# A mixture-of-experts stage rebuilt: tokens in the array and weights streaming, instead of weights in the array

## The chip, the cores and the metric

One core of one Trainium2 chip runs the whole layer in one launch. The metric is the device time of that launch in microseconds. Names: TensorE is PE (PEld its weight loads), VectorE DVE, ScalarE ACT, GpSimd POOL, and SyncE SP, which here only issues DMAs.

## The reference, cut to what matters

A decoder layer on 1024 tokens of width 1024: two kinds of attention, an output projection, a mixture of experts, a norm. The change is in the mixture of experts. Each token takes 4 of 32 experts; for each expert `e` and its tokens `xt[tok]`:

```python
hcat = xt[tok] @ w1[e] + b1[e]                    # 1024 -> 2048
a = jnp.minimum(hcat[:, :D_FF], SWIGLU_LIMIT)
up = jnp.clip(hcat[:, D_FF:], -SWIGLU_LIMIT, SWIGLU_LIMIT)
glu = a * jax.nn.sigmoid(SWIGLU_ALPHA * a)
y = (((up + 1.0) * glu) @ w2[e] + b2[e]) * g[:, None]   # 1024 -> 1024
```

The `y` rows are added into the output by token. All of it is float32. The weights are 8 MiB (w1) and 4 MiB (w2) per expert, 12.58 MB in bytes, 402.7 MB for all 32.

## The kernel before, in words

The stages run one after another: `constants`, `project`, `compress`, `mla`, `nsa`, `route`, `experts`, `final`. `route` writes the residual to `acc`, the normed rows to `hn` (both in DRAM) and a table of work items: one item for each expert, and a further one for each 192 tokens (`CAP`) beyond the first. `experts` loops over the items.

In an item, POOL gathers the token rows from `hn` (L1663, L1665; `idx_next`), PE turns them into `xT` (L1711, L1712), and the up product (L1736) loads 128x128 blocks of `w1` into the array and streams the tokens, N of them, through. N is the item's count rounded up to 8, from 128 to 192: PE branches into one of nine copies of the loop (`choose`). Each float32 matmul stands in the trace as two records. DVE clips and multiplies (L1960 to L1969), ACT computes the sigmoid (L1826). The down product (L1758) does the same with `w2`; ACT adds the bias (L1834, L1835), PE turns the result back (L1723, L1724), ACT and DVE scale it with the gate (L1819, L1949), and POOL scatters it into `acc` with an adding DMA (L1677, L1679).

`w1` lives in eight chunks of 1 MB in SBUF, `w2` in four. SP loads the chunks of item n+1 as PE finishes those of item n (L1577, L1583): the waits on `up_done` and `down_done` set the order. A chunk of `w1` is read from DRAM in runs of 128 floats, 512 bytes, since 128 columns of the row-major matrix are wanted; `w2` in runs of 256. `pick` (L1701) and `addresses` (L1872 to L1885) work out the next item's token rows with one-hot products; `prepare` (L1861) builds the one-hots.

In `route` (L1335) and `project` (L450, L652) the kernel already computes products in another way: each float32 operand is split into two rounded float32r parts, `hi` (ACT, L1402, L559) and `lo` (DVE, the difference, L1476, L652), and three products hi·hi, hi·lo, lo·hi are summed, with the tokens in the array and 512 weight columns streaming.

Of the kernel before, what the change touches and what calls it, by code (L numbers as in the profile page):

```python
# [23 lines left out]
F32 = mybir.dt.float32  # L24
F32R = mybir.dt.float32r
BF16 = mybir.dt.bfloat16
I32 = mybir.dt.int32
# [31 lines left out]
CAP = 192  # L59
VARIANTS = tuple(range(P, CAP + 1, 8))  # L60
MORE = (SEQ - 1) // CAP
EXTRA = SEQ * TOPK // CAP + 1
# [3 lines left out]
FC = 8  # L66
FIRST = 2
DC = 4
# [10 lines left out]


def stored(x):

    return x.rearrange("p (h j f) -> p h j f", h=2, f=P)


def natural(x):

    return x.rearrange("p (j h f) -> p h j f", h=2, f=P)


def place_of(k):

    return (k % 2) * (D // 2) + (k // 2) * P
# [89 lines left out]
def constants(nc, C, F, a):  # L183
    with ExitStack() as ctx:
        M = Mem(nc, ctx, C["sems"])
        rows = M.sb("rows", [19, P])
        rows_b1 = M.sb("rows_b1", [P, 4, P])
        rows_b2 = M.sb("rows_b2", [P, 2, P])
# [9 lines left out]
        it_i = M.sb("it_i", [P, CAP], I32)  # L198
        pS = [M.ps(f"pc{i}", [P, 4, P]) for i in range(4)]
        ld_rows, ld_b, ld_pos, ld_posc = M.sem("c_rows"), M.sem("c_b"), M.sem("c_pos"), M.sem("c_posc")  # L200
# [5 lines left out]
        def _(sp):  # L206
            for r0, name, n in ((0, "attn_norm", 8), (8, "mla_q_norm", 2), (10, "mla_kv_norm", 1),
# [6 lines left out]
            sp.dma_start(rows_b1[:], a["moe_b1"].rearrange("l (g e) (m p) -> (l e m) g p", g=4, p=P)  # L214
                         ).then_inc(ld_b, 16)
            sp.dma_start(rows_b2[:], a["moe_b2"].rearrange("l (g e) (m p) -> (l e m) g p", g=2, p=P)
                         ).then_inc(ld_b, 16)
            F.load_products(sp)
            F.load_positions(sp)
            sp.wait_ge(ld_b, 32)  # L220
# [39 lines left out]
        @block.tensor  # L260
        def _(pe):
            pe.wait_ge(masks, 10)
            pe.wait_ge(ld_rows, 64)
            pe.wait_ge(own, 1)
            nc.tensor.transpose(pS[0][:, 0, 0:19], rows[:], C["ident"][0:19, 0:19])
            nc.tensor.transpose(pS[0][:, 1, 0:NT], pos_r[:], C["ident"][0:NT, 0:NT]).then_inc(tr, 1)
            pe.wait_ge(ld_b, 32)
            for g in range(4):
                nc.tensor.transpose(pS[1][:, g, :], rows_b1[:, g, :], C["ident"][:])
            for g in range(2):  # L270
                last = nc.tensor.transpose(pS[2][:, g, :], rows_b2[:, g, :], C["ident"][:])
            last.then_inc(tr, 1)

        @block.vector
        def _(dve):
# [8 lines left out]
            S.mark(nc.vector.tensor_copy(C["vec"][:], pS[0][:, 0, 0:19]))  # L284
            S.mark(nc.vector.tensor_copy(posp[:, 0:NT], pS[0][:, 1, 0:NT]))
# [4 lines left out]
            dve.wait_ge(tr, 2)  # L290
# [1835 lines left out]
```

## Time and profile before

| what | value |
|---|---|
| runs, device time | 2897.82, 2909.98, 2913.34 us, median 2909.98 |
| profiled execution, span from first to last instruction | 2904.4 us |
| profiled execution's own time outside the span | not on the page; the span is 5.6 us under the median of the runs |
| busy in the span: PE, PEld, DVE, ACT, POOL | 2460.9, 2167.7, 1215.0, 736.5, 263.8 us |
| mean granted TensorE clock | 0.930 |
| moved by DMA | 501.56 MB, of it 435.81 MB by SP's queue |

A busy share is an average over stages: the experts stage is 1861 us of the span, and has to be read by itself. A line of the trace's groups is read as: source line, engine, instruction, output<-inputs, shapes, count, busy us, mean ns of one, and the idle time before with what ended it.

### The profile page before, as it was taken

How to read it: one execution, taken by the hardware profiler on the slowest of the kernel's cores; microseconds unless marked ns; L12 is line 12 of the kernel's file. 1: busy time of each engine (PE TensorE's matmuls, PEld its weight loads, DVE VectorE, ACT ScalarE, POOL GpSimd, SP SyncE). 2: the span in 40 equal slices, each digit the busy share in tenths (PEclk: the TensorE clock that was granted, in tenths of full speed). 3: DMA queues.
4: the chain of work that ended last, by engine and by line, in shares of the span. 5: the costliest groups of instructions: out<-in, count | busy, mean ns of one | idle time of the engine just before them, and what ended most of it. 6: DMA issues, size and time to landing. Idle time of an engine off the chain costs nothing. (4 is left out here: it accounts for less than half of the span.)

```text
span 2904.4 us, 51862 instructions
## 1 busy us (share of the span) xinstructions
PE 2460.9 (85%) x17961; PEld 2167.7 (75%) x17962; DVE 1215.0 (42%) x4009; ACT 736.5 (25%) x2092; POOL 263.8 (9%) x261
## 2 busy tenths in 40 slices
PE   7996887998989478998788788899899996878894
PEld 4664554554568478998788788898899896878894
DVE  3326655776764533343233333343343432223343
ACT  3322444555541111212111112112112111111122
POOL 3110000000022100010010000010011000000010
PEclk9998998999999689999899899899999998989997
DMA  3010000000035588999787899799799995687994
GB/s 133 22 37 10 5 5 15 1 1 2 1 117 175 164 232 237 306 296 284 197 212 205 215 240 306 204 289 291 202 288 306 256 255 148 183 216 203 242 263 146
DMA packets 700955, 501.56 MB, mean 173 GB/s; under 512 B 15171, under 2 KB 674942, under 8 KB 700734
## 3 DMA queue, kind: packets, MB, share of 16 engines
q1 hardware_dynamic: 680958, 435.81, 54.7%
q0 software_dynamic: 16896, 51.91, 7.5%
q10 hardware_dynamic: 2880, 10.49, 0.9%
q8 instruction: 188, 3.08, 0.5%
q14 instruction: 33, 0.27, 0.0%
HBM read 457.52 MB, written 40.63 MB: 172 GB/s over the span
## 5 line engine op out<-in xcount | busy, mean ns | idle before, releaser
L1736 PE MATMUL e_pH<-e_xT,w 128*128 128x128 f32 (+5 forms) x8192 | 1039.9, 291 | 237.0 <-issue 236.5
L1736 PEld LDWEIGHTS e_pH<-e_xT,w 128*128 128x128 f32 x8192 | 1024.2, 198 | 243.6 <-issue 243.6
L1758 PE MATMUL e_pY<-e_hT,w 128*128 128x128 f32 (+5 forms) x4096 | 513.5, 283 | 12.8 <-DMA e_x<-hn,e_idxn 12.7
L1758 PEld LDWEIGHTS e_pY<-e_hT,w 128*128 128x128 f32 x4096 | 497.8, 191 | 15.7 <-DMA e_x<-hn,e_idxn 9.2
L1960 DVE TENSOR_SCALAR e_g<-e_pH,e_b 128x192 f32<-128x192 f32 x256 | 106.6, 416 | 754.1 <-PE e_pH L1736 753.6
L1826 ACT ACTIVATE e_sg<-e_g 128x192 f32<-128x192 f32 x256 | 92.9, 363 | 1120.2 <-DVEq L1963 1120.2
L1834 ACT ACTIVATE e_yT<-e_pY,e_b 128x128 f32<-128x128 f32 x256 | 94.0, 367 | 383.7 <-PE e_pY L1758 383.7
L877 PE MATMUL n_pS<-n_k,n_q 96*128 96x512 f32 (+3 forms) x384 | 151.6, 501 | 25.0 <-ACT n_q L1192 14.6
L1677 POOL DMA_INDIRECT acc<-e_y,e_idx x33 | 53.5, 1620 | 1250.9 <-DVE e_y L1950 1250.9
L979 ACT ACTIVATE n_probs<-n_pS,n_negmax 128x640 f32<-128x640 f32 (+5 forms) x192 | 108.8, 572 | 28.0 <-DVE n_negmax L1010 27.2
L1891 DVE COPY e_xT<-e_pX 128x256 f32<-128x256 f32 x66 | 28.0, 425 | 209.1 <-PE e_pX L1712 209.1
L877 PEld LDWEIGHTS n_pS<-n_k,n_q 96*128 96x128 f32 x384 | 63.2, 199 | 65.7 <-issue 42.2
L1010 DVE TENSOR_REDUCE n_negmax<-n_pS 128x1 f32<-128x640 f32 (+5 forms) x192 | 98.1, 538 | 17.5 <-PE n_pS L882 15.7
L1961 DVE TENSOR_SCALAR e_up<-e_pH,e_b 128x192 f32<-128x192 f32 x256 | 104.4, 408 | 0.0
L440 PE MATMUL pJ<-w_in,uT 128*128 128x416 f32 (+1 forms) x256 | 104.4, 562 | 0.0
L1967 DVE TENSOR_TENSOR e_g<-e_g,e_sg 128x192 f32<-128x192 f32 x256 | 91.7, 358 | 19.2
L900 PE MATMUL n_pT<-ident,n_probs 128*128 128x128 f32 (+1 forms) x592 | 90.9, 281 | 9.4 <-ACT n_probsT L952 9.4
L1969 DVE TENSOR_TENSOR e_hT<-e_g,e_up 128x192 f32<-128x192 f32 x256 | 91.6, 358 | 8.9
L877 PE MATMUL m_pS<-m_qkT 96*128 96x512 f32 (+3 forms) x192 | 85.3, 561 | 5.9 <-issue 3.3
L1949 DVE TENSOR_SCALAR e_y<-e_pX,e_gate 128x256 f32<-128x256 f32 x65 | 31.3, 481 | 132.3 <-PE e_pX L1724 132.3
L1335 PE MATMUL r_pM<-r_parts,r_mixh 128*128 128x512 f32 x256 | 81.8, 401 | 5.6 <-DVE r_parts L1476 5.6
L900 PEld LDWEIGHTS n_pT<-ident,n_probs 128*128 128x128 f32 (+1 forms) x592 | 61.7, 139 | 30.8 <-ACT n_probsT L952 16.7
(349 smaller groups left out, 2912.9 us busy)
## 6 DMA issues: line engine op xcount, KB each, us to landing
w<-in_moe_w SPq DMA_DIRECT2D x512, 512.0 KB, 8.3
w<-in_moe_w SPq DMA_DIRECT2D x128, 1024.0 KB, 8.6
x_t<-in_x SPq DMA_DIRECT2D x8, 512.0 KB, 3.6
w<-in_w_out SPq DMA_DIRECT2D x8, 512.0 KB, 5.4
r_x<-in_x SPq DMA_DIRECT2D x8, 512.0 KB, 4.8
acc<-r_h ACTq DMA_DIRECT2D x8, 512.0 KB, 5.5
hn<-r_hn ACTq DMA_DIRECT2D x8, 512.0 KB, 4.1
f_h<-acc SPq DMA_DIRECT2D x8, 512.0 KB, 8.1
```

The costliest lines, as they stand in the source:

```text
L440: last = nc.tensor.matmul(pJ[i][:, 0:c1 - c0], uT[:, k, :], w_in[i][:, k, :], start=(k == 0), stop=(k == KT - 1))
L877: nc.tensor.matmul(pS[:, c0:c1], q, self.keys(u, u.k0 * P + c0, u.k0 * P + c1), start=True, stop=not (diag or far))
L900: last = nc.tensor.transpose(self.pT[seq % 2][0:rows, k, :], self.probs[:, n % RING, col:col + rows], self.C["ident"][:])
L979: last = nc.scalar.activation(self.probs[:, n % RING, c0:c1], self.pS[n % 2][:, c0:c1], ACT.Exp, bias=self.negmax[:, n % RING, k:k + 1], a ...
L1010: last = nc.vector.tensor_reduce(self.negmax[:, s % RING, k:k + 1], self.pS[s % 2][:, c0:c1], AX_X, ALU.max, negate=True)
L1736: last = nc.tensor.matmul(pH[c % 2][:, two, 0:N], W.w1[c][:, k, two, :], xT[:, k, 0:N], start=(k == 0), stop=(k == KT - 1))
L1758: last = nc.tensor.matmul(pY[c % 2][:, m, 0:N], W.w2[c][:, k, m * P:(m + 1) * P], hT[:, k, 0:N], start=(k, m) == steps[0], stop=(k, m) == ...
L1826: nc.scalar.activation(sg[:, c % 2], g1[:, c % 2], ACT.Sigmoid, scale=ALPHA).then_inc(sg_ready, 1)
L1834: nc.scalar.activation(yT0[:, k, :], pY[c % 2][:, m, 0:P], ACT.Identity, bias=b2[:, k:k + 1])
L1960: S.mark(V.tensor_scalar(g1[:, c % 2], pH[c % 2][:, 0, 0:CAP], b1[:, c:c + 1], LIMIT, ALU.add, ALU.min))
L1961: V.tensor_scalar(up[:, c % 2], pH[c % 2][:, 1, 0:CAP], b1[:, FC + c:FC + c + 1], LIMIT, ALU.add, ALU.min).then_inc(h_read, 1)
L1967: S.mark(V.tensor_tensor(g2[:, c % 2], g1[:, c % 2], sg[:, c % 2], ALU.mult))
```

## The change

Each item is now computed with the tokens as stationary operand: 128 tokens in the array, weights streaming in 512-column matmuls into PSUM (`pU`, four banks, and `pD`, two). Weights come in twelve units of 1 MB per item, eight of `w1` (128 full rows) and four of `w2` (2x128 rows), into six `raw` rooms. ACT rounds each unit into `hi`, DVE computes `lo` (four rooms each), and PE does three products for each block. Biases are added by a one-hot matmul from a bf16 table of three parts that POOL builds at the start. `CAP` becomes 160: tokens beyond 128 (up to 32, the "rest") go through plain float32 matmuls on `raw`, in four groups of 32 output partitions, each group a quarter of the columns. PE does up(n), then down(n-1), and between the units the small transposes, which share one PSUM bank `pT`: each fill of the bank waits until the one before is emptied (`filled`, `emptied`). Gather and scatter of the second part work on quarters of rows. The layout of rows by halves (`stored`, `natural`) is dropped in `route` and `final`.

```diff
-CAP = 192
+CAP = 160
...
-DC = 4
+GROUPS = P // REST
+QUARTER = D // GROUPS
+UP, DOWN = KT, 4
+UNITS = UP + DOWN
+RAW, SPLIT = 6, 4
...
+    def load_up(self, sp, r, k, e=0):
+        w1 = self.a["moe_w1"].rearrange("l e (k p) c -> k (l e) p c", p=P)
+        sp.dma_start(self.raw[r][:], w1[k, bass.ds(e, 1)].rearrange("a p c -> (a p) c")).then_inc(self.loaded[r], 16)
+
+    def load_down(self, sp, r, k, e):
+        w2 = self.a["moe_w2"].rearrange("l e (k two p) d -> k (l e) p two d", p=P, two=2)
+        sp.dma_start(self.raw[r][:].rearrange("p (two d) -> p two d", two=2),
+                     w2[k, bass.ds(e, 1)].rearrange("a p two d -> (a p) two d")).then_inc(self.loaded[r], 16)
...
+            def free(q):
+                sp.wait_ge(lo_ready, q - RAW + 1)
+                sp.wait_ge(tail_done, q - RAW + 1)
...
             with sp.Fori(1, last) as n:
-                W.load(sp, n, expert(sp, n))
+                for p in range(UNITS):
+                    free(number(n, p))
+                    if p == 0:
+                        e = expert(sp, n)
+                    if p == UP:
+                        e = expert(sp, n - 1)
+                    if p < UP:
+                        W.load_up(sp, slot(p), p, e)
+                    else:
+                        W.load_down(sp, slot(p), p - UP, e)
...
+            pool.tensor_copy(bias_b[0:BIAS_ROWS], bias_f[:]).then_inc(b_split, 1)
...
+            pool.tensor_tensor(bias_f[:], bias_f[:], bias_b[0:BIAS_ROWS], ALU.subtract).then_inc(b_split, 1)
...
+            pool.wait_ge(bias_ready, 1)
+            gather(1)
+            with pool.Fori(1, last) as n:
+                gather(n + 1)
+                scatter(n - 1)
...
+            def turn(of, c0, n, f):
+                pe.wait_ge(emptied, f)
+                for j in range(n):
+                    last = T.transpose(pT[:, j, :], of[:, c0 + j * P:c0 + (j + 1) * P], C["ident"][:])
+                last.then_inc(filled, 1)
...
+            def products(q, sl, out, banks, xs, steps, first, frees_raw):
+                a_hi, a_lo = xs
+                pe.wait_ge(hi_ready, q + 1)
+                for a in (a_hi, a_lo):
+                    for k, c0 in steps:
+                        for b in range(banks):
+                            last = T.matmul(bank(out, b), a[:, k, :], hi[sl][:, c0 + 512 * b:c0 + 512 * b + 512],
+                                            start=first and a is a_hi and (k, c0) == steps[0], stop=False)
+                pe.wait_ge(lo_ready, q + 1)
+                for k, c0 in steps:
+                    for b in range(banks):
+                        before, last = last, T.matmul(bank(out, b), a_hi[:, k, :],
+                                                      lo[sl][:, c0 + 512 * b:c0 + 512 * b + 512],
+                                                      start=False, stop=False)
+                if frees_raw:
+                    before.then_inc(tail_done, 2)
+                last.then_inc(main_done, 1)
+
...
+            def rest_up(k, r):
+                for j in range(GROUPS):
+                    c = slice(QUARTER * j, QUARTER * j + QUARTER)
+                    last = T.matmul(pR[REST * j:REST * j + REST], xt[:, k % 2, REST * (k // 2):REST * (k // 2) + REST],
+                                    raw[r][:].rearrange("p (two c) -> p two c", two=2)[:, :, c],
+                                    start=(k == 0), stop=False)
...
+            def rest_down(k, r):
+                for j in range(GROUPS):
+                    c0 = D * (k % 2) + QUARTER * j
+                    last = T.matmul(pR[REST * j:REST * j + REST, 0], ht[:, k % 2, REST * (k // 2):REST * (k // 2) + REST],
+                                    raw[r][:, c0:c0 + QUARTER], start=(k == 0), stop=False)
...
+            def up(n, rest, between, start=False):
+                for p in range(UP):
+                    q, sl = (p, p % SPLIT) if start else (number(n, p), p % SPLIT)
+                    if p == 0:
+                        pe.wait_ge(emptied, 2 if start else fill_x(n) + 1)
...
+                    products(q, sl, pU, 4, (x_hi, x_lo), [(p, 0)], p == 0, p % 2 and not rest)
+                    between(p)
+                    if p % 2 and rest:
+                        if p == 1 and not start:
+                            pe.wait_ge(rest_read, n)
+                            pe.wait_ge(y_read, n)
...
+                        for k in (p - 1, p):
+                            last = rest_up(k, k % RAW if start else slot(k))
+                        last.then_inc(tail_done, 2)
+                pe.wait_ge(sel_ready, 1 if start else n + 1)
...
+                if start:
+                    pe.wait_ge(bias_ready, 1)
+                for b in range(4):
+                    last = T.matmul(bank(pU, b), sel_u[:], bank(bias_b, b), start=False, stop=True)
...
+                last.then_inc(up_done, 1)
...
+            def down(n, p0, rest, between):
+
+                for i in range(DOWN):
+                    p = p0 + i
+                    if i == 0:
+                        pe.wait_ge(y_read, n)
+                        pe.wait_ge(emptied, fill_h(n) + (3 if p0 else 2))
+                    products(number(n, p), p % SPLIT, pD, 2, (h_hi, h_lo), [(2 * i, 0), (2 * i + 1, D)], i == 0,
+                             i % 2 and not rest)
+                    between(i)
+                    if i % 2 and rest:
...
+            with pe.Fori(1, last) as n:
+                def between_up(p):
+                    if p == 0:
+                        pick(n + 1, fill_pick(n))
+                    if p == 3:
+                        pe.wait_ge(h_ready, n)
+                    if 3 <= p < 6:
+                        turn_h(p - 3, fill_h(n))
+
+                def between_down(i):
+                    if i < 3:
+                        turn_x(n + 1, i, fill_x(n + 1))
+                by_size(n, lambda rest: up(n, rest, between_up))
+                by_size(n - 1, lambda rest: down(n, UP, rest, between_down))
...
+            def part_hi(q, r, sl, n_loads):
+                act.wait_ge(W.loaded[r], 16 * n_loads)
+                if q is not None:
+                    act.wait_ge(main_done, q - SPLIT + 1)
+                nc.scalar.copy(hi[sl][:], raw[r][:]).then_inc(hi_ready, 1)
...
+            with act.Fori(1, last) as n:
+                for p in range(UNITS):
+                    unit(n, p)
+                    if p == 0:
+                        turned_hi(x_hi, 0, fill_x(n))
+                        sigmoid(n)
+                    if p == 1:
+                        turned_rest(xt, fill_x(n) + 1)
+                    if p == 2:
+                        turned_hi(x_hi, 1, fill_x(n) + 2)
+                    if p == 3:
+                        results(n)
+                    if p == 7:
+                        turned_hi(h_hi, 0, fill_h(n))
+                    if p == 8:
+                        turned_rest(ht, fill_h(n) + 1)
+                    if p == 9:
+                        turned_hi(h_hi, 1, fill_h(n) + 2)
...
+            def part_lo(q, r, sl, reused=True):
+                dve.wait_ge(hi_ready, q + 1)
+                if reused:
+                    dve.wait_ge(main_done, q - SPLIT + 1)
+                V.tensor_tensor(lo[sl][:], raw[r][:], hi[sl][:].bitcast(F32), ALU.subtract).then_inc(lo_ready, 1)
...
+            def turned_lo(to_lo, to_hi, half, f, turns):
+                V.tensor_tensor(to_lo[:, c], pT[:], to_hi[:, c].bitcast(F32), ALU.subtract).then_inc(emptied, 1)
...
+            with dve.Fori(1, last) as n:
+                S = Steps(own, (n - 1) * OWN + n0)
+                for p in range(UNITS):
+                    part_lo(number(n, p), slot(p), p % SPLIT)
+                    if p == 0:
+                        clipped()
+                        turned_lo(x_lo, x_hi, 0, fill_x(n), TURNS * n - 2)
+                    if p == 1:
+                        dve.wait_ge(sg_ready, n)
+                        S.mark(V.tensor_tensor(sg[:], g[:], sg[:], ALU.mult))
+                    if p == 2:
+                        S.wait(dve)
+                        V.scalar_tensor_tensor(u[:], u[:], 1.0, sg[:], ALU.add, ALU.mult).then_inc(h_ready, 1)
+                        turned_lo(x_lo, x_hi, 1, fill_x(n) + 2, TURNS * n - 1)
+                    if p == 4:
+                        addresses(n + 1, S, fill_pick(n))
+                    if p == 5:
+                        select(sel_u, n)
+                        select(sel_d, n - 1).then_inc(sel_ready, 1)
+                    if p == 6:
+                        prepare(n + 2, range(0, NT // 2))
+                    if p == 7:
+                        turned_lo(h_lo, h_hi, 0, fill_h(n), TURNS * n)
+                    if p == 8:
+                        prepare(n + 2, range(NT // 2, NT))
+                    if p == 9:
+                        turned_lo(h_lo, h_hi, 1, fill_h(n) + 2, TURNS * n + 1)
+                    if p == 10:
+                        current(n)
+                    if p == 11:
+                        linear(n)
```

In this diff `number(n, p)` counts the units, 12 an item; `slot(p)` is the raw room; ACT's `turned_hi`, `turned_rest` copy `pT` out; `linear` clips the gate half (and the rest) from PSUM, `clipped` the other; `TURNS`, `fill_x`, `fill_pick`, `fill_h` number the seven fills of `pT` in an item.

## Rows read from the trace of the kernel before

**Rows 1.** Windows of the experts stage: from:to, length, busy us and count by engine, clock

```profile
core 0: us, PE busy (x) PEld busy (x) DVE busy (x) ACT busy (x) POOL busy (x), PEclk, DMA share, GB/s
1000.00:1500.00 500.00, 442.13 (x3816) 439.10 (x3816) 181.41 (x630) 94.05 (x304) 46.73 (x36) 0.94 0.98 259
...
2500.00:2861.00 361.00, 304.80 (x2544) 303.11 (x2544) 120.82 (x420) 64.50 (x208) 31.19 (x24) 0.92 0.77 205
```

**Rows 2.** Waits, who waited for whom: us in total, times, longest us

```profile
PE e_pH L1736 <- issue: 236.5, 21, 24.2
```

**Rows 3.** The DMA queue SP's own waits

```profile
SPq L1579 <- PE e_pH L1736: 554.8, 118, 30.1
```

**Rows 4.** Groups by line and shape: names, shapes, count, busy us, mean ns, idle before

```profile
L1736 PE MATMUL e_pH<-e_xT,w 128*128 128x128 f32 x4096 | 479.4, 280 | 61.9 <-issue 61.6
...
L1736 PE MATMUL e_pH<-e_xT,w 128*128 128x184 f32 x256 | 42.8, 331 | 24.2 <-issue 24.2
L918 PE MATMUL n_pO<-n_probsT,n_v 128*64 128x512 f32 x144 | 34.3, 601 | 0.0
```

**Rows 5.** Order of time, PE in the stage before: start us, us, engine, line, instruction

```profile
893.48 0.39 PE L1335 MATMUL r_pM<-r_parts,r_mixl 128*128 128x512 f32 x1
...
896.90 0.39 PE L1335 MATMUL r_pM<-r_parts,r_mixl 128*128 128x512 f32 x1
...
900.93 1.09 PE L1347 MATMUL r_pX<-ident,r_hn 128*128 128x128 f32 x8 [0.24 <-DVE r_hn L1445]
```

**Rows 6.** Order of time, PE at products into the two halves of the output partitions

```profile
710.28 1.03 PE L922 MATMUL n_pO<-n_cmpT,n_vc 128*64 128x512 f32 x4
```

**Rows 7.** Groups by line and shape, ScalarE and VectorE

```profile
L559 ACT CAST w_hi<-rawT 128x2048 fp32r<-128x2048 f32 x2 | 3.7, 1893 | 0.0
...
L652 DVE TENSOR_TENSOR w_lo<-rawT,w_hi 128x2048 fp32r<-128x2048 f32 x2 | 4.5, 2288 | 0.3 <-ACT w_hi L559 0.3
L1949 DVE TENSOR_SCALAR e_y<-e_pX,e_gate 128x256 f32<-128x256 f32 x65 | 31.3, 481 | 132.3 <-PE e_pX L1724 132.3
L1432 DVE TENSOR_TENSOR r_h<-r_pM,r_x 128x512 f32<-128x512 f32 x16 | 11.1, 692 | 43.3 <-PE r_pM L1335 43.3
L1861 DVE TENSOR_SCALAR e_onehot<-e_slots,e_place 128x256 bf16<-128x256 f32 x264 | 72.3, 349 | 0.0
L1881 DVE TENSOR_TENSOR e_tmp<-e_tmp 128x2 f32<-128x2 f32 x33 | 5.3, 161 | 0.0
```

**Rows 8.** Windows, columns as in rows 1: at the start, and at two stalls of PE

```profile
10.00:20.00 10.00, 0.00 (x0) 0.00 (x0) 2.95 (x8) 1.71 (x3) 0.00 (x0) 1.00 1.06 383
2347.00:2350.00 3.00, 0.00 (x0) 0.00 (x0) 0.00 (x0) 2.16 (x6) 0.00 (x0) 1.00 0.85 256
2350.00:2357.00 7.00, 4.54 (x17) 4.55 (x18) 0.00 (x0) 0.35 (x1) 0.00 (x0) 0.52 0.26 84
1483.00:1491.00 8.00, 7.05 (x63) 7.08 (x64) 0.80 (x3) 2.00 (x9) 0.00 (x0) 1.00 1.16 282
```

**Rows 9.** DMA issues: KB each, median us from issue to landing

```profile
x_t<-in_x SPq DMA_DIRECT2D x8, 512.0 KB, 3.6
...
e_x<-hn,e_idxn POOLq DMA_INDIRECT x66, 7.0
```

**Rows 10.** Order of time, GpSimd beside VectorE in the stage before

```profile
835.49 0.61 POOL L1300 CAST r_mixh<-mixT 128x512 fp32r<-128x512 f32 x1 [168.32 <-POOLq L1137]
837.61 1.49 POOL L1300 CAST r_mixh<-mixT 128x512 fp32r<-128x512 f32 x1
```

**Rows 11.** Order of time, the first matmul and the end of the experts stage

```profile
1000.46 3.76 PE L1736 MATMUL e_pH<-e_xT,w 128*128 128x136 f32 x15 [8.81 <-issue]
...
2867.83 1.62 POOL L1677 DMA_INDIRECT acc<-e_y,e_idx  x1 [28.91 <-DVE e_y L1950]
...
2879.09 0.36 SPq L2014 DMA_DIRECT2D f_g<-in_final_norm  x1
```

**Rows 12.** Order of time, PE around one stall of the experts stage

```profile
2352.46 3.83 PE L1736 MATMUL e_pH<-e_xT,w 128*128 128x160 f32 x13 [5.50 <-issue]
```

More of the change, by code:

```diff
@@ L75 @@
 PI_IN = 3.1415925
[L81 to L93, printed above, removed]
 class Steps:
@@ L264, in _ @@
             pe.wait_ge(own, 1)
[L265 to L272, printed above, removed]
+            nc.tensor.transpose(pS[:, 0, 0:19], rows[:], C["ident"][0:19, 0:19])
+            nc.tensor.transpose(pS[:, 1, 0:NT], pos_r[:], C["ident"][0:NT, 0:NT]).then_inc(tr, 1)
         @block.vector
@@ L1659, in _ @@
+            for p in range(DOWN):
+                free(number(last, p))
+                if p == 0:
+                    e = expert(sp, last - 1)
+                W.load_down(sp, slot(p), p, e)
         @block.gpsimd
@@ new lines, in by_size, with between_first @@
+            def by_size(n, run):
+                left = pe.value_load(one(W.tab[0:1, bass.ds(n, 1), 1:2]), min_val=-SEQ * 64, max_val=SEQ)
+                with pe.If(left <= P):
+                    run(False)
+                with pe.Else():
+                    run(True)
+            last = n_items(pe)
+            pick(0, 0, True)
+            for part in range(3):
+                turn_x(0, part, 1)
+            def between_first(p):
+                if p == 0:
+                    pick(1, 4)
@@ new lines, in _ @@
+            for p in range(DOWN):
+                unit(last, p)
+                if p == 0:
+                    turned_hi(x_hi, 0, fill_x(last))
+                    sigmoid(last)
+                if p == 1:
+                    turned_rest(xt, fill_x(last) + 1)
+                if p == 2:
+                    turned_hi(x_hi, 1, fill_x(last) + 2)
+                if p == 3:
+                    results(last)
+            turned_hi(h_hi, 0, fill_h(last) - 1)
+            turned_rest(ht, fill_h(last))
@@ L1847, in _ @@
+            turned_hi(h_hi, 1, fill_h(last) + 1)
+            results(last + 1)
         @block.vector
@@ L1991, in _ @@
-            results(last, 3)
-            assert S.n == OWN, S.n
+            last = n_items(dve)
+            prepare(1, range(NT))
+            for q in range(UP):
+                part_lo(q, q % RAW, q % SPLIT, q >= SPLIT)
+                if q == 3:
+                    turned_lo(x_lo, x_hi, 0, 1, 0)
+                    turned_lo(x_lo, x_hi, 1, 3, 1)
+                if q == 4:
+                    addresses(1, S, 4)
+                if q == 5:
+                    select(sel_u, 0).then_inc(sel_ready, 1)
+                if q == 6:
+                    prepare(2, range(NT))
@@ new lines, in _ @@
+            assert S.n == OWN, S.n
+            S = Steps(own, (last - 1) * OWN + n0)
+            for p in range(DOWN):
+                part_lo(number(last, p), slot(p), p % SPLIT)
+                if p == 0:
+                    clipped()
+                    turned_lo(x_lo, x_hi, 0, fill_x(last), TURNS * last - 2)
+                if p == 1:
+                    dve.wait_ge(sg_ready, last)
+                    S.mark(V.tensor_tensor(sg[:], g[:], sg[:], ALU.mult))
+                if p == 2:
+                    S.wait(dve)
+                    V.scalar_tensor_tensor(u[:], u[:], 1.0, sg[:], ALU.add, ALU.mult).then_inc(h_ready, 1)
+                    turned_lo(x_lo, x_hi, 1, fill_x(last) + 2, TURNS * last - 1)
```

555 lines of the change are left out of this document (240 added, 315 removed).

## The prediction

> **What bounds the kernel now.** I read the order of time first, to find the stage. The first expert matmul starts at 1000.5 us and the last scatter at 2867.8 us [rows 11]: 32 items in about 1861 us (to the last down product at 2861), 58.1 us each. Then the windows of this stage [rows 1]. In the first 500 us the DMA engines are busy 98% while moving 259 GB/s, and PE 442 of 500 us; in the last 361 us the DMA share is 77% and PE 84%. DVE and ACT are busy 36% and 19%. So weights and PE bound the stage together, which the waits confirm from both sides: PE stands 236.5 us before L1736 for nothing the profile names, that is for weights [rows 2], and the queue that issues them waits 554.8 us for PE to give chunks back [rows 3]. What the change can win is the 58.1 us of an item; the 1000 us ahead and the tail behind stay.
>
> The groups by shape give the items [rows 4]. A float32 matmul leaves two records, an item 256 of them at L1736: 4096 with N = 128 are 16 items of at most 128 tokens; 256 with N = 184 are one item; the four shapes between hold the other 15. With CAP at 160 the item of 184 splits: 33 items, 17 without rest, 16 with.
>
> **The parts of an item, by engine.** PE: 15 matmuls of 512 float32r columns start between 893.48 and 896.90 us, 0.228 us each [rows 5], at full clock. A unit has twelve: 2.74 us; twelve units 32.8. Eight transposes take 1.09 us in all [rows 5], so four about 0.45; five fills of four or two with x and h make 2.2, the pick 0.55, six bias matmuls 1.4. Sum 37 us without rest; before, PE was busy 0.88 of 58 us [rows 1], 51 us an item.
> The rest: four groups of 32 output partitions. The trace has products into two halves: four records of 512 columns fit in 1.03 us [rows 6], and a lone one lasts 0.60 [rows 4], so they ran in two pairs, 0.43 us apart; in a row they would take 1.9. If four groups run abreast as two did, a pair of up units costs 4 steps, 1.7 us, with the change of shape 2.0; a down pair the same. Up 8 us, down 4. Bounds: 0 if they vanish in stalls, and 28 + 14 us if they run one by one. I take abreast, the nearest row.
> The rows show two groups abreast and no more. The Trainium skill, "TensorEngine Tiling (Array Packing)", Tiling Modes, has four column tiles of 128x32 that work in parallel, and says that changing the mode drains the engine. By the page's four tiles a pair costs what I take; by no more than the two of the rows, 3.7 us, and rival 2 below. No run here shows four.
> ACT: 12 casts of 2048 columns at 1.89 [rows 7], 22.7; with copies, sigmoid and results about 30 us. Not the bound.
> DVE: 12 differences of 2048 columns at 2.29 [rows 7], 27.5. From PSUM 256 columns take 0.48 and 512 columns with two inputs 0.69 [rows 7]: about 1.1 ns a column. So `linear` 2.0, `clipped` 1.3, four `turned_lo` 2.8; two passes over 1280 columns 1.5 each; one-hots 8 x 0.26 plus their set-up 2.8; some 14 small ones at 0.15 [rows 7] 2.2. Sum 42 us.
> DMA: 12.58 MB plus gather and scatter. In long runs the queues moved 383 GB/s [rows 8]: 33 us, with the gather's and scatter's share 37. A lone 1 MB unit: 512 KB landed in 3.6 us [rows 9], the other half adds 1.4 at 383 GB/s: 5.0 us; a second one behind it 2.75 more.
> No engine alone reaches 58 us. The largest sums are DVE 42 and, with rest, PE 49. If that decided, the stage would shrink by a quarter.
>
> **What lies in a row.** It does not decide, since the engines are tied closely. Raw rooms come back in pairs (`tail_done`), six rooms in all; `lo` has four; `pT` is one bank, and each of its fills waits for DVE. Two places hold PE. After unit p=9, `turn_x(1)` waits for `turned_lo` of p=0 of the next round, behind DVE's units 10, 11, `linear`, 0 and `clipped`. After unit p=4, `turn_h(1)` waits for `turned_lo` of p=7. Call the ends of these two waits B and A, and walk the round; N is without rest, R with.
> From A to B. PE frees the pair 4,5: 0.2 + 2.7 = 2.9 (R: + turn 0.5 + rest 2.0 = 5.4). Units 10, 11 land at 7.9, 10.6 (R 10.4, 13.1). ACT casts 11 by 12.5 (R 15.0), DVE splits it by 14.8 (17.3), `linear` 16.8 (19.3). Unit 0 of the next round waits for pair 6,7 and for SP's read of the expert number, 1.5: cast at 17.3 (21.3), split 19.6 (23.6), `clipped` 20.9, `turned_lo` 21.6 (25.6).
> From B to A. PE frees pair 8,9 with two units and turns at 6.1 (with a down rest 10.1). Unit 4 lands 11.1, cast 13.0, split 15.3. Then DVE alone: addresses 1.7, unit 5 2.3, selects 0.5, unit 6 2.3, one-hots 1.4, unit 7 2.3, `turned_lo` 0.7: 26.5. With down rest all comes 4.0 later: 30.5. With an up rest in units 0,1 the pair that feeds unit 6 is late: 28.2; with both 32.3.
> Half the items have a rest, so the means are 23.6 and 29.4: 53.0 us a round. Successive DVE instructions overlap by 0.08 us (eight of 0.349 [rows 7] come at 0.26): -1.0, 52.0.
> PE stands in each round some 6 us before B and 3 to 5 us before A. After a stall of 5.5 us [rows 12] the granted clock was 0.52 from 2350 to 2357 us, some 4.6 us beyond the end of the stall; from 1483 to 1491, where PE pauses under 1 us, it stayed 1.00 [rows 8]. Here the matmuls after the stall are in the chain, at 1.2 in place of 2.4 GHz for about 4.2 us: 2.1 us lost for each stall above 5 us, 1.5 such stalls a round: +3.1. Bounds: 0 and 5.
> A round: 55.1 us.
>
> **Beside and around.** The gather of the next item (issue 2.0, landing 7.0 [rows 9]) starts once the scatter (2867.8 to 2879.1, 11.3 us [rows 11]) is through, and is there some 9 us before PE turns it: nothing. `route` and `final`: contiguous rows in place of halves, under 3 us in all, taken as 0; the bias rows' transposes leave `constants`, which lay beside other work. The start gets longer: POOL splits 3072 columns of bias by four casts and two differences. A cast of 512 took 0.61 us alone and 1.49 beside DVE [rows 10], so by columns 30 to 60 us, say 45; only then comes gather(1), 9 us. The first loop round starts at about 1050 us, with item 0's up product inside that time. Then 32 rounds, 1763. Behind them the last h turns (2 + 4.5), down 12, results 1.6, scatter 11.3: 31. `final` stays 25.3 (2879.1 to 2904.4).
> Sum: 1050 + 1763 + 31 + 25 = 2869 us of span, against 2904.4. The median of the runs is 5.6 us above that span: 2875; I say 2870, 1.4% faster. The kernel before would be met at a round of 56.2.
>
> **The rivals.**
> 1. The clock stays up, or the chain is shorter by some us (units land sooner, a `lo` room is free earlier). For it: stalls before A of 3 us, whose like is not in the rows; against: every long one there lowered the clock. A round of 49 to 52: 2675 to 2770, middle 2740.
> 2. The groups of the rest go two abreast, not four. Place: `rest_up`, `rest_down`, in 16 items. Price: a pair 1.7 us more, up 7, down 3.5, and in the chain at both waits: on average 5 us a round: 60, 2870 + 160 = 3030. It decides as soon as a pair costs PE over 2.4 us in place of 2.0, since a round has only 1.1 us to give. For it: two abreast is all the trace shows; against: nothing in the rows limits the second.
> 3. Weights land later. Beside gather, scatter and the second unit of a pair, 1 MB may take 6.5 us in place of 5.0, as the queues gave 259 GB/s in this stage [rows 1], there in 512-byte runs. Both chains have one landing: +3 us, a round of 58: 2965. That also would leave the gain to the wait and not to the work.
> 4. The ties don't bind and DVE's sum decides: 44 us a round with some loss, 2515. Against it: PE cannot turn before DVE is three units ahead, and the rooms of those units come from PE.
>
> **How the numbers follow.** Chances: forecast 0.50 (its own range 2780 to 2950, a round of 52.3 to 57.6), rival 1 0.20, rival 2 0.12, rival 3 0.12, rival 4 0.06. Under 0.5%, about 15 us, no change can be told. Faster: 0.31 of the forecast, all of rivals 1 and 4: 0.57. Same: 0.07 of the forecast, 0.01 of rival 3: 0.08. Slower: 0.35. The range, 2690 to 3000, leaves out rival 4, most of rival 2 and the edges of the rest.
>
> **What would show it.** Rounds by the starts of p=0's matmuls: 55 us, some 49 without rest at full clock. PE idle twice a round, before a transpose, released by DVE's `turned_lo`, 3 to 6 us. The clock below 1 in one or two stretches a round. DVE busy about 76%, DMA share 0.6 to 0.7. `rest_up` matmuls starting four at a time, 0.43 us a step; 0.86 or 1.7 makes rival 2. Units landing 5 us after issue; 6.5 makes rival 3. The forecast is wrong in kind if PE's idle is not before the turns, or if DVE has no gaps.

## The result and the profile after

The changed kernel takes 3044.1 us (median of four runs, 3036.7 to 3050.7) against 2903.9 us (2895.4 to 2913.3): 1.048 times as long, 95% interval 1.045 to 1.051. The profiled execution has a span of 3035.0 us. The forecast said 2870, faster, with a range up to 3000; the kernel is slower, and lies above the range. A and B are, as in the prediction, the ends of PE's two waits in a round, and a round runs from one B to the next; rounds differ by whether the items in them have a rest.

The page of the kernel after, the busy time and the granted clock in forty slices:

```profile
PE 2418.2 (80%) x12693; PEld 1672.3 (55%) x12694; DVE 1899.0 (63%) x3313; ACT 1404.3 (46%) x1758; POOL 434.4 (14%) x266
...
PEclk9998998999997698889889989889888998988896
```

Windows of the experts stage, beside [rows 1]: from:to, length, busy us and count by engine, granted clock, DMA share, GB/s:

```profile
1100.00:1500.00 400.00, 316.24 (x1644) 228.85 (x1644) 270.75 (x322) 209.53 (x159) 65.68 (x27) 0.89 0.67 239
2000.00:2500.00 500.00, 395.42 (x1988) 287.26 (x1987) 344.20 (x408) 266.54 (x200) 87.65 (x36) 0.89 0.68 241
```

No engine is full: PE 79%, DVE 68%, ACT 52%, the DMA share 0.67 where it was 0.98. The bound of before, weights and PE together, is gone, and no engine has taken its place, only waiting. The waits say for whom (us in total, times, longest), where [rows 2, 3] had PE waiting for weights and their queue for PE:

```profile
DVE e_lo L1937 <- ACT e_hi L1859: 626.3, 234, 8.1
ACT e_hi L1859 <- DMA raw<-in_moe_w: 589.5, 239, 8.5
PE e_pT L1711 <- DVE e_xlo L1943: 232.5, 35, 34.6
...
PE e_pT L1711 <- DVE e_hlo L1943: 190.1, 33, 7.9
ACT e_hi L1859 <- PE e_pU L1734: 144.5, 38, 6.0
ACT e_hi L1859 <- PE e_pD L1734: 76.1, 32, 4.7
```

and the DMA queue's own, the largest two:

```profile
SPq L1622 <- PE e_pR L1744: 575.5, 64, 61.1
SPq L1622 <- PE e_pU L1734: 470.7, 68, 14.6
```

Put end to end, these waits are the forecast's ring: PE before the turns waits for DVE, DVE for ACT's cast, the cast for a landing, the landing for a room that PE gives back. One wait B in order of time (start us, us, engine, line, instruction; in brackets the idle time before and who ended it):

```profile
1287.42 1.08 PE L1734 MATMUL e_pD<-e_lo,e_hhi 128*128 128x512 f32 x4
1294.61 0.69 PE L1711 MATMUL e_pT<-ident,e_x 128*128 128x128 f32 x2 [6.10 <-DVE e_xlo L1943]
1294.95 2.06 PE L1729 MATMUL e_pD<-e_hi,e_hhi 128*128 128x512 f32 x4
1296.80 1.75 PE L1729 MATMUL e_pD<-e_hi,e_hlo 128*128 128x512 f32 x4
1298.39 1.10 PE L1734 MATMUL e_pD<-e_lo,e_hhi 128*128 128x512 f32 x4
```

Behind the stall of 6.1 us four products take 2.06 us where four at full clock take 1.08. The clock is at 1.2 GHz there and again behind wait A, as the windows of both show (columns as above):

```profile
1294.00:1299.00 5.00, 4.39 (x13) 3.60 (x14) 4.17 (x3) 1.63 (x2) 0.00 (x0) 0.58 0.20 84
1267.00:1271.00 4.00, 0.04 (x1) 0.05 (x1) 4.00 (x8) 2.93 (x3) 3.69 (x2) 0.57 1.03 421
1271.00:1277.00 6.00, 6.00 (x23) 4.92 (x24) 3.15 (x5) 1.63 (x2) 0.16 (x1) 0.72 0.23 40
```

From the starts of the `sg` product (L2079), 1069.9 to 2961.4 us, 32 rounds take 59.1 us each. The end of DVE's `turned_lo` marks A and B in every round. By what the round holds, its first one left out, the means are these; the walk is the forecast's, without its terms for the clock (+3.1) and for overlap (-1.0):

| rest in up / in the down before | rounds | B to A, walk | B to A | A to B, walk | A to B | round |
|---|---|---|---|---|---|---|
| no / no | 8 | 26.5 | 31.2 | 21.6 | 23.6 | 54.9 |
| no / yes | 9 | 30.5 | 35.5 | 21.6 | 24.0 | 59.5 |
| yes / no | 8 | 28.2 | 31.6 | 25.6 | 28.0 | 59.6 |
| yes / yes | 6 | 32.3 | 36.1 | 25.6 | 28.5 | 64.6 |

Between the kinds the differences came out near the walk, within 0.9 us, but for one: from B to A an up rest adds 0.4 us where the walk has 1.7. All are late by 2.0 to 2.9 us from A to B, and by 3.4 to 5.0 from B to A. Why the second is more stands in the order of time at units 6 and 7, SP's queue, then POOL, then ACT:

```profile
1254.61 0.98 SPq L1529 DMA_DIRECT2D raw<-in_moe_w  x2
...
1252.15 2.68 POOL L1656 DMA_INDIRECT acc<-e_y,e_idx  x1 [38.32 <-ACT e_y L1882]
1255.13 3.45 POOL L1658 DMA_INDIRECT acc<-e_y,e_idx  x1 [0.30 <-issue]
...
1262.56 1.90 ACT L1859 CAST e_hi<-raw 128x2048 fp32r<-128x2048 f32 x1 [5.29 <-DMA raw<-in_moe_w]
1265.65 1.90 ACT L1859 CAST e_hi<-raw 128x2048 fp32r<-128x2048 f32 x1 [1.19 <-DMA raw<-in_moe_w]
```

Two units asked for at 1254.6, while the scatter runs, are cast from 1262.6 on, 8.0 us later. Over all rounds, from the queue's start to the landing, the first unit of a pair takes 4.8 us at p = 0, 2 and 4 and 5.0 at p = 10, and the second, asked for 0.6 us later, 6.6 to 6.8; unit 6 takes 7.3 and unit 7 9.8, and unit 8, asked for behind it, 6.6 (medians).

### The profile page after: what moved, and what is told of

Read it like the earlier page. It is cut to its first block and busy times, and to the rows that moved or that the text cites. A ratio compares the mean times of both kernels' runs of the same rounds, so it can differ in the third digit from the quotient of the medians.

```text
span 3035.0 us, 40183 instructions
## 1 busy us (share of the span) xinstructions
PE 2418.2 (80%) x12693; PEld 1672.3 (55%) x12694; DVE 1899.0 (63%) x3313; ACT 1404.3 (46%) x1758; POOL 434.4 (14%) x266
## 5 line engine op out<-in xcount | busy, mean ns | idle before, releaser
L1937 DVE TENSOR_TENSOR e_lo<-raw,e_hi 128x2048 fp32r<-128x2048 f32 x396 | 906.4, 2290 | 637.1 <-ACT e_hi L1859 626.3
L1859 ACT CAST e_hi<-raw 128x2048 fp32r<-128x2048 f32 x396 | 752.5, 1901 | 823.8 <-DMA raw<-in_moe_w 589.5
L1729 PE MATMUL e_pU<-e_hi,e_xhi 128*128 128x512 f32 x1056 | 334.3, 442 | 2.1 <-DVE e_xlo L1943 1.7
L1729 PE MATMUL e_pU<-e_hi,e_xlo 128*128 128x512 f32 x1056 | 305.2, 414 | 0.0
L1734 PE MATMUL e_pU<-e_lo,e_xhi 128*128 128x512 f32 x1056 | 292.7, 400 | 0.0
L1729 PEld LDWEIGHTS e_pU<-e_hi,e_xhi 128*128 128x128 f32 x1056 | 203.3, 206 | 80.5 <-issue 23.5
L1729 PEld LDWEIGHTS e_pU<-e_hi,e_xlo 128*128 128x128 f32 x1056 | 215.7, 204 | 51.1
L1734 PEld LDWEIGHTS e_pU<-e_lo,e_xhi 128*128 128x128 f32 x1056 | 205.5, 195 | 46.6
L1711 PE MATMUL e_pT<-ident,e_u 128*128 128x128 f32 x330 | 62.8, 310 | 193.2 <-DVE e_hlo L1943 190.1
L1729 PE MATMUL e_pD<-e_hi,e_hhi 128*128 128x512 f32 x528 | 174.9, 458 | 1.5 <-DVE e_hlo L1943 1.5
L1729 PE MATMUL e_pD<-e_hi,e_hlo 128*128 128x512 f32 x528 | 153.8, 416 | 0.0
```

Of the source, the lines that this page charges most:

```text
L1711: last = T.transpose(pT[:, j, :], of[:, c0 + j * P:c0 + (j + 1) * P], C["ident"][:])
L1729: last = T.matmul(bank(out, b), a[:, k, :], hi[sl][:, c0 + 512 * b:c0 + 512 * b + 512], start=first and a is a_hi and (k, c0) == steps[0], ...
L1734: before, last = last, T.matmul(bank(out, b), a_hi[:, k, :], lo[sl][:, c0 + 512 * b:c0 + 512 * b + 512], start=False, stop=False)
L1859: nc.scalar.copy(hi[sl][:], raw[r][:]).then_inc(hi_ready, 1)
L1937: V.tensor_tensor(lo[sl][:], raw[r][:], hi[sl][:].bitcast(F32), ALU.subtract).then_inc(lo_ready, 1)
```

## The experiments

Theory: the round is the ring walked in the forecast, and it lost its gain to two things inside it, the landing beside the scatter and the clock behind each stall. Rivals: the engines' own sums decide; only the clock; only the landings. Each edit is to the kernel after the change. Times are medians beside the kernel before on the same chip, at 2897.8 to 2903.1 us.

**Rooms returned one by one.**

```diff
-                    before.then_inc(tail_done, 2)
+                    before.then_inc(tail_done, 1)
...
-                    products(q, sl, pU, 4, (x_hi, x_lo), [(p, 0)], p == 0, p % 2 and not rest)
+                    products(q, sl, pU, 4, (x_hi, x_lo), [(p, 0)], p == 0, not rest)
...
-                        for k in (p - 1, p):
+                        for k in ((0, 1) if p == 1 else (p,)):
...
```

> The change ends at 3044 us, a round of 59.1 us. Edit: raw rooms come back one by one (each unit adds 1 to tail_done; with a rest the first two units still together, the others after their own rest products), nothing else. T1, the tied chain decides (rooms in pairs, one landing in each chain, the turns behind DVE): the chain behind each stall starts one unit, 2.7 us, earlier at both waits, a round 4 to 5 us shorter without rest, less with it (the smaller rest steps change the shape of the array twice as often): about 55.5, 2900 to 2940 us. T2, engines' own sums decide (DVE 42, PE with rest 49 us plus clock): no change, 3030 to 3060. T3, late landings decide by themselves: rooms asked for singly land sooner too, 2900 as in T1, but with landings at 5 us.

Measured: 2895.3 us, ratio 0.998 (0.996 to 1.000), 54.6 us a round; by kind, in the order of the table, 48.1, 52.6, 58.5, 61.3. PE's waits before the turns:

```profile
PE e_pT L1711 <- DVE e_xlo L1943: 143.6, 35, 34.4
PE e_pT L1711 <- DVE e_hlo L1943: 120.8, 33, 5.7
```

One counter, raised by one in place of two, with the rest products done unit by unit to match (the first two units still as a pair), gives back 149 us, more than the whole loss of 140 and 5 more than expected. The engines' sums were not the bound. This run alone does not say how much of the gain is the room and how much the landing: a unit asked for singly also lands sooner (median 4.9 us against 6.6 for all units, 5.2 against 7.3 for unit 6). The next run and the one without scatter part the two.

**Rooms returned at once where there is no rest.**

```diff
+                            if frees:
+                                last.then_inc(tail_done, frees)
+                                frees = 0
...
+                    products(q, sl, pU, 4, (x_hi, x_lo), [(p, 0)], p == 0, UP if p == 0 and not rest else 0)
```

> Edit: where an item has no rest, PE never reads the raw rooms, and its first product of up (or down) hands all eight (or four) back at once; the room is then held by DVE's difference alone. With a rest all stays as in the change (pairs). T1: in rounds without rest neither stall has a landing in its chain any more, DVE's own sum (42 us) or a little more is left: 43 to 48 us in place of 54.6; rounds with both rests stay at 64.5, mixed ones lie between; mean about 54, 2860 to 2910 us. T2, the sums decide: no change, 3030 to 3060. T3, late landings by collision with scatter and gather: no-rest rounds lose the 2 to 3 us of the late pair only, 2980 to 3010.

Measured: 2915.1 us, ratio 1.005 (1.003 to 1.007), 55.4 us a round; by kind 46.1, 53.5, 60.4, 64.5. The kind without rest fell by 8.8 us, though here units take longer to land (median 7.6 us), and the one with both stayed to 0.1. The time is 5 us above what was expected: of the mixed kinds the one with a down rest fell by 6.0, the one with an up rest rose by 0.8. So in rounds without rest the return of the rooms closed the ring: 8.8 us is more than a late landing alone could give back.

**The clock held through the stalls.**

```diff
+            def keep(out, count):
+                for _ in range(count):
+                    T.matmul(bank(out, 0), zero[:], bank(bias_b, 0), start=False, stop=False)
...
+                    if p == 4:
+                        keep(pU, 20)
...
+                    if i == 1:
+                        keep(pD, 24)
```

> Edit: ahead of the two turns that stall, PE multiplies a tile of zeros with bias columns into the bank it is adding up in (adds nothing): 20 products of 512 columns (4.6 us) before the turn of h after unit 4, 24 (5.5 us) before the turn of x after unit 9. If the clock is lost by the stall (price 2 to 3 us each, two a round), the granted clock stays near 1 through the stage and a round is 3 to 5 us shorter: 2890 to 2950 us. If the clock's loss is hidden, because DVE is late anyway: 3030 to 3060. If the products only push PE later where a stall is shorter than 4.6 us: slower than 3060.

Here `zero` is a tile of zeros, so the products add nothing; the 20 stand before the turn of h, the 24 before the turn of x. Measured: 2952.4 us, ratio 1.018 (1.015 to 1.022), 2 us above what was expected, 56.6 us a round; the windows of the stage:

```profile
1100.00:1500.00 400.00, 377.39 (x2022) 256.19 (x2021) 284.49 (x337) 217.88 (x164) 71.97 (x28) 0.99 0.70 253
2000.00:2500.00 500.00, 478.81 (x2554) 319.75 (x2553) 351.42 (x415) 270.07 (x205) 88.20 (x34) 0.98 0.68 245
```

PE does 10 us of useless work a round and the round is 2.5 us shorter: the clock's loss was in the chain. Where the up part has no rest, a stall of 3.2 to 3.4 us (means) stays before A, and there the clock still falls.

**No scatter.** Left out are both scatters of an item into `acc` and POOL's waits for them, so the output lacks the experts' part.

> Edit: the two scatters of each item into acc are left out (the output is then not the sum); their descriptors, their traffic and POOL's waits for them go. If the scatter's collision is what makes the units behind it land at 7.7 in place of 5.2 us, the median landing falls from 6.6 to about 5.3 and a round loses 2.5 to 3 us: 2945 to 2965 us of time, the tail's 11 us included. If the landings are late for another reason (the pairs' own second unit): landings stay at 6.6, and only the tail goes, 3025 to 3040.

Measured: 2962.5 us, ratio 1.021 (1.017 to 1.026), 57.0 us a round, 2.1 less. The wait before A falls from 190.1 to 120.8 us in all, the one before B stays, which names the chain that the scatter touched:

```profile
PE e_pT L1705 <- DVE e_xlo L1937: 232.7, 35, 34.7
...
PE e_pT L1705 <- DVE e_hlo L1937: 120.8, 33, 4.8
```

And in order of time at the same place, SP's queue and ACT, the units asked for at 1250.0 are cast from 1254.8 on:

```profile
1249.96 0.98 SPq L1529 DMA_DIRECT2D raw<-in_moe_w  x2
...
1254.82 1.91 ACT L1853 CAST e_hi<-raw 128x2048 fp32r<-128x2048 f32 x1 [2.20 <-DMA raw<-in_moe_w]
```

That is 4.9 us in place of 8.0; over all rounds unit 6 lands after 4.8 us in place of 7.3, unit 7 after 6.6 in place of 9.8 (medians). Whether the scatter's traffic or something else of it delays the loads is not separated. One thing expected was wrong: the median landing on the page stayed at 6.5 us. It is that of a pair, the first unit at 4.8 and the second at 6.6; it never said that a lone unit lands late.

**Both at once.** No scatter, and the 20 + 24 products of zeros.

> Edit to the change as it is: the scatters left out and the 20 + 24 products of zeros in, both at once, to see whether the two terms that the forecast lacked account for its miss. If they are separate terms: a round loses 2.5 (clock) and 2.1 us (landing) or somewhat more, since the stall before the turn of h is then short enough to be covered whole: 59.1 to 54.0-54.5, 2860 to 2885 us; a round without rest at 50 (the forecast's walk at full clock gives 47 to 48). If they overlap, the clock's loss being hidden behind the late landing: 55.5 and more, 2900 or above.

Measured: 2868.1 us, ratio 0.987 (0.983 to 0.992), 54.1 us a round; by kind 48.4, 52.8, 56.3, 60.6. The window of the stage shows the clock whole:

```profile
1100.00:1500.00 400.00, 391.81 (x2144) 264.34 (x2146) 295.53 (x347) 229.42 (x173) 32.23 (x14) 1.00 0.65 247
```

In the kind without rest B to A is 26.5 us and A to B 22.0; the walk has 26.5 and 21.6. Alone the two edits take 2.7 and 2.0 us off this kind, together 6.5: with the landing in time the stall before A is short enough for the 20 products to cover it, as the wait shows.

```profile
1148.91 4.49 PE L1753 MATMUL e_pU<-e_biasb,e_zero 128*128 128x512 bf16 x20
1153.69 0.44 PE L1706 MATMUL e_pT<-ident,e_u 128*128 128x128 f32 x2 [0.29 <-DVE e_hlo L1946]
```

So in a round without rest 2.7 us are the landing, and with the landing in time the clock is worth 3.8. The order matters: with the clock taken first it is 2.0 and then 4.5, since the late landing leaves a stall that the 20 products don't cover. In rounds with an up rest the products of zeros reach beyond the wait (PE does not idle before A), and this kernel can't be set against the walk there.

**The bias rows off POOL.** ACT makes the four casts, DVE the two differences after its first turns.

```diff
+            act.wait_ge(b_split, 1)
+            nc.scalar.copy(bias_b[0:BIAS_ROWS], bias_f[:]).then_inc(b_split, 1)
...
+                    dve.wait_ge(b_split, 2)
+                    V.tensor_tensor(bias_f[:], bias_f[:], bias_b[0:BIAS_ROWS], ALU.subtract).then_inc(b_split, 1)
...
```

> Edit to the change as it is: the split of the bias rows (four casts, two differences of 3072 columns) leaves POOL, where it took 25 us beside DVE's table and one-hots; ACT makes the casts and DVE the differences, after its first turned_lo. T1: DVE was slowed by POOL from 989 to 1014 us (eight one-hots 10.5 us in place of 2.2, single small operations 2.7 and 5.0 us), and stood on the path of the first turn of x: the loop starts 12 to 18 us sooner, rounds stay at 59.1: 3026 to 3034 us. Rival, item 0's weights and the gather decide the start, or the moved work costs as much where it now lies: no change, 3038 to 3050.

Measured: 3025.4 us, ratio 1.043 (1.039 to 1.046). The loop's first `sg` product comes at 1049.9 in place of 1069.9 us, and the median of the runs falls by 18.7. In the profiled executions a round takes 59.5 in place of 59.1. That is 11 us in all, less than the 14 us between the runs of the kernel after the change, whose profiled execution was its shortest run where this one's was its longest, so it is not shown to be an effect of the edit. DVE in order of time, the kernel after the change:

```profile
989.40 2.73 DVE L2042 TENSOR_SCALAR items<-e_extra 128x27 f32<-128x27 f32 x1
...
993.25 4.97 DVE L2046 TENSOR_TENSOR items<-e_extra,items 128x27 f32<-128x27 f32 x1
...
1003.90 10.52 DVE L1954 TENSOR_SCALAR e_onehot<-e_slots,e_place 128x256 bf16<-128x256 f32 x8
...
1023.15 0.68 DVE L1943 TENSOR_TENSOR e_xlo<-e_pT,e_xhi 128x512 fp32r<-128x512 f32 x1
```

beside POOL's differences:

```profile
992.17 5.98 POOL L1676 TENSOR_TENSOR e_biasf<-e_biasf,e_biasb 96x3072 f32<-96x3072 f32 x1
...
1003.91 5.98 POOL L1682 TENSOR_TENSOR e_biasf<-e_biasf,e_biasb 32x3072 f32<-32x3072 f32 x1
```

and DVE again with the bias rows moved:

```profile
987.95 0.21 DVE L2042 TENSOR_TENSOR items<-e_extra,items 128x27 f32<-128x27 f32 x1
...
990.68 2.19 DVE L1950 TENSOR_SCALAR e_onehot<-e_slots,e_place 128x256 bf16<-128x256 f32 x8
...
1001.60 0.68 DVE L1939 TENSOR_TENSOR e_xlo<-e_pT,e_xhi 128x512 fp32r<-128x512 f32 x1
```

An operation of 27 columns takes 4.97 us beside POOL and 0.21 without, and the first `turned_lo` of x comes 21.5 us earlier. Of these, DVE was 2.8 us ahead before POOL's first cast (the operation at 989.40 stands at 986.64 there). POOL's own 24 us were never the price; what they did to DVE was. The Trainium skill, "SBUF — State Buffer", SBUF: two separate sides, says that DVE and GpSimd share a pair of ports as an exclusive lock, held for a whole instruction, where DVE has two inputs in SBUF and GpSimd reads SBUF, as in this pair; by that rule the 4.97 us are the rest of the difference of 5.98 that began 1.1 us before, and the trace agrees: 993.25 + 4.97 = 998.22, 992.17 + 5.98 = 998.15.

**All releases together.** Without a rest as in the second experiment; with one, rest products from the third unit on go ahead of the main ones and return their room.

```diff
+                    if p > 1 and rest:
+                        pe.wait_ge(hi_ready, q + 1)
+                        rest_up(p, p % RAW if start else slot(p)).then_inc(tail_done, 1)
+                    products(q, sl, pU, 4, (x_hi, x_lo), [(p, 0)], p == 0, UP if p == 0 and not rest else 0)
```

> Edit: both releases together. Without a rest all rooms come back with the first product; with a rest each unit from the third on runs its rest products ahead of its main ones and returns its room with them, the first two still as a pair. T1, the tied chain of rooms: no-rest rounds as in the early release, 46 us; rounds with a rest 2 to 4 us below those of the single release (52.6, 58.5, 61.3), since a room now comes back 2.7 us sooner: mean 51 to 53, 2790 to 2840 us. Rival, with a rest PE itself decides (49 us of work, plus the clock and two more changes of the array's shape): rest rounds no shorter than with the single release, mean 53.5 to 54.5, 2850 to 2890 us.

Measured: 2844.0 us, ratio 0.981 (0.978 to 0.983), 53.1 us a round; by kind 46.0, 51.1, 57.3, 60.7. It lies between the two expectations. The kinds with a rest are 0.6 to 1.5 us below the single release, not 2 to 4: the room was no longer the whole of their chain.

**The same with 8 + 8 products of zeros.**

> Edit: the combined release and, ahead of the two turns, 8 products of zeros each (1.8 us of PE) in place of idle. If what stalls are left (some 3 us) still lower the clock and that is in the chain: another 1 to 2 us a round, 2740 to 2790 us. If PE's time is now the chain, the 1.8 us twice a round come on top: up to 3.6 us a round more than the combined release alone, 2900 us and above.

Measured: 2757.5 us, ratio 0.951 (0.948 to 0.953), 50.4 us a round; by kind 43.6, 48.1, 53.5, 58.9. A window of the stage, clock 1.00 with no useful work taken away:

```profile
1100.00:1500.00 400.00, 377.71 (x2084) 262.11 (x2100) 316.98 (x377) 245.64 (x186) 62.72 (x32) 1.00 0.75 279
```

A round without rest is now 1.6 us above the forecast's sum for DVE, 42 us; DVE is busy for 39.2 us of it.

**All three edits together:** the combined release, the 8 + 8 products of zeros, and the bias rows off POOL.

> Edit: the combined release, the 8 + 8 products of zeros and the bias split off POOL, all three. If the parts add: the 2757 us of the first two less the 19 us that the third gave by itself: 2735 to 2745 us. If DVE, now the engine that sets a round without rest, also sets the start with the moved differences on it: 2745 to 2760.

Measured: 2733.7 us (2729.1 to 2737.0), ratio 0.941 (0.937 to 0.946), 50.2 us a round, the loop's first `sg` product at 1054.3 us: 5.9% below the kernel before, 10.2% below the change as it was made (2733.7 / 3044.1 = 0.898).

## Why the prediction was wrong, by its own steps

The kind of the bound was right. The forecast failed in terms of its sum, each of them so that it came out too short: the chain from B to A (the landing beside the scatter was left out), the clock (too few stalls counted), the overlap, the start, and the end behind the last round.

- **What bounds the kernel, and the kind of the new bound: right.** PE stalls twice a round before a transpose released by `turned_lo`; the rooms' return decides (first two experiments). PE idles 6.0 us before B, as forecast, and before A 4.0 to 4.2 with an up rest but 7.4 to 7.7 without, where the forecast had 3 to 5 for all.
- **The sums.** The cast of 2048 columns takes 1901 ns (1.89 taken), the difference 2290 (2.29). PE's 37 us: with 8 + 8 products of zeros a round without rest, 43.6, holds 2.6 of idle and 3.6 of zeros, which leaves 37.4. DVE was to be 76% busy (42 of 55.1) and is 67% (39.6 of 59.1): the round is longer and DVE's sum 2.4 us smaller.
- **The rest groups: right.** 16 records of a pair (2 k, four groups) in 1.92 us, 2.0 taken:

```profile
1422.22 1.92 PE L1744 MATMUL e_pR<-raw,e_xt 128*32 128x512 f32 x16
```

  The next start is at 1424.08. Rival 2, two abreast, is out; four column tiles work at once, as the page "TensorEngine Tiling (Array Packing)" of the Trainium skill, Tiling Modes, has them.
- **From A to B: near by size, not in every term.** 21.6 walked, 22.0 at full clock; in the 22.0 stands a table load of ACT that the walk lacks (see the overlap below), made up by an earlier landing and by the overlap.
- **From B to A: failed at "then DVE alone".** That sentence let units 6 and 7 be there when DVE came to them. They are asked for while POOL scatters, and unit 6 lands after 7.3 us, not 5.0; DVE waits for its cast. Cost 2.7 us without rest, 2.1 over all. Rival 3 named this very collision, but put it into both chains, 3 us together; it is in one, at 2.7 us or less. It should have been in the forecast's sum, since the scatter's place (behind `results`, p = 3) could be read off the code.
- **The clock: size right, count wrong.** I took 2.1 us a stall and 1.5 stalls a round, 3.1. Without rest it is 1.9 us a stall and two, 3.8 (the run without scatter against the one with products of zeros too: 2.0 from B to A, 1.7 from A to B). The second stall was 7.7 us long here, and where it is little more than 3 us the clock falls too. Rival 1's hope, that short stalls leave the clock up, fell with it.
- **Overlap of DVE's instructions, -1.0: wrong.** At full clock and without the scatter a round without rest takes 48.4, the walk's 48.1 and not 47.1. The overlap itself is there (a difference lasts 2.29 us and the next instruction begins 2.21 after its start); two things that the walk lacked take it back. The cast of unit 4 ends 13.3 us behind B, not 13.0. And ACT loads a table, 1.28 us, ahead of its cast of unit 0 in every one of the 32 rounds, and DVE waits for that cast. From the run without scatter and with products of zeros, in order of time, A at 1255.1 and B at 1277.2:

```profile
1269.89 1.28 ACT L1862 ACT_TABLE_LOAD   x1 [2.21 <-DMA raw<-in_moe_w]
1271.18 1.90 ACT L1862 CAST e_hi<-raw 128x2048 fp32r<-128x2048 f32 x1
1273.20 2.29 DVE L1940 TENSOR_TENSOR e_lo<-raw,e_hi 128x2048 fp32r<-128x2048 f32 x1 [1.40 <-ACT e_hi L1862]
```

  Unit 0 is there 14.8 us behind A, before the 15.4 of the walk, and its cast ends at 18.0, not 17.3: the load costs 0.7 us of its 1.28.
- **The round.** 50.2 forecast without rest, 54.9 measured: 2.7 landing, 0.7 clock, 1.0 overlap, 0.3 left. Over all kinds the miss is 4.0 us, 32 rounds 128 us. In rounds with a rest 0.3 to 1.2 us stay unassigned, if clock and overlap cost there what they cost without. With an up rest the table load is whole in the chain: DVE idles 2.9 us before the difference of unit 0, 1.3 or less without (means). No run leaves the load out, so its price is read from the trace and not tested.
- **The start: failed.** B of the first loop round is at 1067.8 us, not about 1050: +17.8. I priced POOL's split as a wait of its own (45, measured 24 from 989 to 1013) and not what it does to DVE; with the split off POOL the loop starts 16 to 20 us earlier (the kernels of the last experiment and of the bias rows). That it then starts at 1049.9, the forecast's number, is chance: the forecast had the split in its path.
- **The end: failed by bookkeeping.** I counted 31 us from the end of the last round to the end of the scatter. But a round was measured from B to B, and behind the last B lie two more down units and their rest before any turn of h: B 2959.3, first turn of h 2975.3, `f_g` 3009.8, 50.5 in all: +19.5. The scatter (11.1) and `final` (25.2) were right.

17.8 + 128 + 19.5 = 165.3 us; 2869 forecast and 3035.0 measured differ by 166.

The break-even round of 56.2 was only 1.1 us above the forecast, while the ring had three terms (landing, clock, overlap) that could each move it by as much, all upward. The chance of slower, 0.35, gave that too little, and the range stopped at 3000 because it held no error for the start and the end.

## What to carry to other kernels

Where engines are tied in a ring, walk it, but put every transfer of the round on the same clock line: a landing time holds for the place where it was measured, and the scatter that shares the queues belongs into the walk. Look first at when a buffer is given back; here one counter raised by one in place of two was worth 149 us. Where a stall of PE can't be removed, products of zeros into the bank that is being added up keep the clock (87 us from 16 of them a round); they cost nothing only as long as they end before the wait does. And mark where a period is measured from, then count what lies behind the last mark.

## What the runs showed of the hardware

- The granted clock fell at stalls of PE of 3 to 4 us as at those of 6: with the rooms returned singly PE idles 3.9 and 3.2 us before A and B without rest, and the clock is at its lower level, 1.2 GHz, for 3.8 us around each (means). At the idle times of 0.9 to 1.5 us before A and B in rounds without rest of the last kernel it stayed at 2.4 GHz.
- A POOL operation on SBUF can stop DVE until it ends: 4.97 us for 27 columns. The other way round, an issue of the scatter takes 3058 ns of POOL (mean of 33), where one took 1.62 us in the kernel before [rows 11]:

```profile
L1658 POOL DMA_INDIRECT acc<-e_y,e_idx x33 | 100.9, 3058 | 10.1 <-issue 10.1
```

  The mean hides two kinds. Where a difference of DVE (both inputs in SBUF) runs already when the issue begins, as in 58 of the 66 issues of the two scatters, the issue ends 1.44 to 1.50 us behind that difference's end. The other 8, with DVE idle or its difference begun no more than 0.02 us earlier, take 1.55 to 1.59. One of each, in order of time:

```profile
1139.73 2.29 DVE L1937 TENSOR_TENSOR e_lo<-raw,e_hi 128x2048 fp32r<-128x2048 f32 x1 [1.47 <-ACT e_hi L1859]
1140.07 3.40 POOL L1658 DMA_INDIRECT acc<-e_y,e_idx  x1 [0.30 <-issue]
...
3000.61 1.55 POOL L1658 DMA_INDIRECT acc<-e_y,e_idx  x1 [0.30 <-issue]
```

  1139.73 + 2.29 = 1142.02, and the issue ends at 1143.47, 1.45 later. So POOL's issue stood still until DVE's instruction was through.

- A megabyte lands 4.8 us after its issue when alone; the second of two, asked for 0.6 us apart, lands 2.5 us behind the first. Beside the two scatters of an item (640 KB together) the first takes 7.3 us and the second 9.8.
